# Rolling TensorE's four head rounds of a token mixer into one hardware loop

## The chip, the core and the metric

The kernel runs on one core of a Trainium2 chip. The metric is the device time of one execution in microseconds (us); the kernel before has a median of 1231.42 us over three runs (1231.16 to 1231.68).

## The reference

One layer of a streaming encoder for 1024 prompt frames and 32 sample frames, D_MODEL = 1024, everything in float32:

```
mod = silu(c) @ W_ada + b_ada                    # six rows of 1024
h   = rmsnorm(x) * (1 + scale1) + shift1
proj = h @ W_in                                  # 1024 x 4096: q, k, v, gate of 4 retention heads
                                                 # and q, forget gate, input, gate of 4 HGRN2 heads
o   = chunked linear recurrences of both groups, head norm, swish gate
x   = x + gate1 * (o @ W_out)
x   = x + gate2 * hier_moe(rmsnorm(x) * (1 + scale2) + shift2)   # 16 SwiGLU experts, 2 a token
y   = rmsnorm(x)
```

The four retention heads and the four HGRN2 heads are independent of each other. Their final states are outputs too.

## The kernel before

The program has five phases: condition (x normalised, the modulation), mixers, output (o @ W_out and the router), experts, combine. Each phase is a block in which every engine has its own instruction stream; the streams meet through semaphores only. A matrix product in nearly full float32 is made of three matmuls, high by high, high by low and low by high parts.

The change lies in the mixers phase, in TensorE's stream (`def _(pe)`, line 873). The phase makes R = 4 rounds, one for each pair of a retention head and an HGRN2 head. A round on TensorE is:

- nine "turned pieces" (`turned_piece`, lines 874 to 888, p = 3 to 11): 24 matmuls of 352 columns each, which wait until ScalarE has read the bank (t_read, line 879, and lo_done, line 877);
- then a software pipeline over nine tiles of frames, i = 0 to 10 with NT = 9. Tile 0 of it is the sample's 32 frames (w < P = 128), the others are 128 prompt frames. Step i holds `exponents(i)`, `project(i, 0)`, `scores(i-1)`, `turn_out(i-2)`, `retention_scores(i-1)`, `project(i, 1)` with `turn_log(i+1)` inside it, and `mix(i-1)`; `condition` makes the modulation's later columns at i = 2 and 5;
- in steps 9 and 10 three more pieces (`next_piece`, line 1040) that already belong to the next round's first product, so that ScalarE has work for the next round's start. The last round has none.

Each piece, tile and wait is written out in Python. SyncE, GpSimd, ScalarE and VectorE run the four rounds as a hardware loop (`with act.Fori(0, R) as g`, line 696): semaphores only count up, so the value waited for depends on g and is made by `counts(e, g)` (line 553), which keeps g * m + 4 in registers for a few m. TensorE alone has the four rounds written out (line 890), each wait with a constant:

```
for g in range(R):
    n = {m: g * m + PRIMED for m in (1, 2, 8, 9, 12, 32, 64)}
```

TensorE's sequencer reads the stream in order. A wait rides on the weight load or matmul behind it, or, where there are more waits than one, on a semaphore instruction of its own (EVENT_SEMAPHORE), which the sequencer executes. `carry(e, idle)` (line 144) is such an instruction with an increment of a semaphore that nobody waits for. TensorE's stream in the experts phase is already a hardware loop over 15 experts (line 1795) with branches inside (lines 2158, 2161, 2170).

At a round's end stand `next_piece(2)` (i = 10) and `turn_out(8)` (line 1032, waits for normed_done and out_done, then transposes twice at line 1036); behind them comes piece p = 3 of the next round (line 885), for which ScalarE must have read bank 0 (lines 717 and 718).

Of the kernel before, what the change touches and what calls it, by code (L numbers as in the profile page):

```python
# [27 lines left out]
P = 128  # L28
# [38 lines left out]
PRIMED = 4  # L67
# [74 lines left out]
def carry(e, idle):  # L142

    e.sem_inc(idle, 1)
# [314 lines left out]
def phase_mixers(nc, s):  # L459
# [6 lines left out]
    R = HEADS  # L466
    with ExitStack() as ctx:
# [69 lines left out]
        cleared, idle, fetched = sem("cleared"), sem("idle"), sem("fetched")  # L537
# [15 lines left out]
        def counts(e, g):  # L553

            n = {m: e.snap(g * m + PRIMED) for m in (1, 2, 8, 9, 12, 16, 32, 36, 64, 80)}
            n["round"] = e.snap(g * 1)
            return n
# [315 lines left out]
        def _(pe):  # L873
            def turned_piece(j, c, units, free):

                if c == 0:
                    pe.wait_ge(lo_done, units)
                if free is not None:
                    pe.wait_ge(*free)
                some_frames = pieces[c]  # L880
                for k in range(KD):
                    whi, wlo = high_of(j)[:, k, :], low_of(j)[:, k, :]
                    xhi, xlo = s.h_hi[:, k, some_frames], s.h_lo[:, k, some_frames]
                    out = bank[c][:, 0:PIECE]
                    pe.matmul(out, whi, xhi, start=(k == 0), stop=False)
                    pe.matmul(out, whi, xlo, start=False, stop=False)
                    last = pe.matmul(out, wlo, xhi, start=False, stop=(k == KD - 1))
                last.then_inc(t_done, 1)

            for g in range(R):  # L890
                n = {m: g * m + PRIMED for m in (1, 2, 8, 9, 12, 32, 64)}

                def project(i, half):

# [32 lines left out]
                def turn_log(i):  # L927

                    w = frames(i)
                    if i == 0:  # L930
                        pe.wait_ge(logf_done, n[1] + 1)
                    pe.wait_ge(lfl_done, n[9] + i)
                    pe.wait_ge(ar_done, n[9] + max(i - 1, 0))
                    pe.transpose(ps_tr[0:w, 3, :], log_f[:, at(i):at(i) + w], ident).then_inc(lft_done, 1)

                def exponents(i):

                    w = frames(i)
                    pe.wait_ge(lfl_done, n[9] + (i + 1))
                    pe.wait_ge(exp_done, n[9] + i)  # L940
                    pe.wait_ge(v_done, n[9] + i)
                    pe.wait_ge(masked_done, n[9] + max(i - 1, 0))
                    pe.wait_ge(ahc_done, n[8] + max(i - 2, 0))
                    if i == 0:
                        pe.wait_ge(t_read, n[12] + 12)
                        pe.wait_ge(cleared, 2)
                    front = ps_p[(i + 1) % 2].rearrange("p (c l) -> p c l", l=P)
                    parts = [(ps_cum[:, 0:w], steps[0:w, 8, 0:w]), (ps_d[:, :, 0:w], steps[0:w, 4:8, 0:w])]
                    parts += [(front[:, lo:hi, 0:w], steps[0:w, lo:hi, 0:w])
                              for lo, hi in ([(0, 4)] if w == P else [(0, 1), (3, 4)])]  # L950
                    for out, table in parts:
                        pe.matmul(out, lf_hi[0:w, :], table, start=True, stop=False)
                        last = pe.matmul(out, lf_lo[0:w, :], table, start=False, stop=True)
                    last.then_inc(d_done, 1)

                def scores(i):

                    w = frames(i)
                    pe.wait_ge(rot_done, n[9] + (i + 1))
                    pe.wait_ge(qkt_done, n[9] + i)  # L960
                    pe.wait_ge(kl_done, n[9] + (i + 1))
                    pe.wait_ge(ar_done, n[9] + i)
                    for c in range(2):
                        pe.transpose(ps_tr[:, c, 0:w], rot[0:w, c].rearrange("p a d -> p (a d)"), ident[0:w, 0:w])
                    pe.transpose(ps_tr[0:w, 2, :], k_lv[:, 0, 0:w], ident).then_inc(tr_done, 1)
                    pe.wait_ge(ql_done, n[9] + (i + 1))
                    pe.wait_ge(exp_done, n[9] + min(i + 2, NT))
                    pe.wait_ge(ah_done, n[9] + i)
                    pe.wait_ge(ahc_done, n[8] + max(i - 1, 0))
                    block = lambda j: slice(32 * j, 32 * j + 32)  # L970
                    if w == P:
                        for j in range(2):
                            pe.matmul(wide[block(j), 64:128], k_lv[:, 1, block(j)], q_lv[:, 0, 64:128],
                                      start=True, stop=True)
                    for c in range(SMALL):
                        for j in (2, 3, 0, 1) if w == P else (0,):
                            pe.matmul(lv[block(j), c, :], k_lv[:, 3 + c, block(j)], q_lv[:, 2 + c, block(j)],
                                      start=True, stop=True)
                    if w == P:
                        for j in (2, 0):  # L980
                            pe.matmul(wide[block(j), 32 * j + 32:32 * j + 64], k_lv[:, 2, block(j)],
                                      q_lv[:, 1, block(j + 1)], start=True, stop=True)
                    for j in (3, 2, 1, 0) if w == P else (0,):
                        tok = slice(at(i) + 32 * j, at(i) + 32 * j + 32)
                        last = pe.matmul(lv[block(j), SMALL, :], hk[:, tok], hq[:, tok], start=True, stop=True)
                    last.then_inc(lv_done, 1)

                def retention_scores(i):
                    w = frames(i)
                    pe.wait_ge(qkt_done, n[9] + (i + 1))  # L990
                    pe.wait_ge(ar_done, n[9] + i)
                    pe.matmul(ps_a[0:w, 0:w], k_t[:, 0:w], q_t[:, 0:w], start=True, stop=True).then_inc(ra_done, 1)

                def mix(i):

                    w, b = frames(i), i % 2
                    st = s_pr if i else s_sa
                    pe.wait_ge(v_done, n[9] + (i + 1))
                    pe.wait_ge(kdec_done, n[9] + (i + 1))
                    pe.wait_ge(qd_done, n[9] + (i + 1))  # L1000
                    pe.wait_ge(normed_done, n[9] + i)
                    pe.wait_ge(s_done, n[9] + i)
                    pe.wait_ge(ar_done, n[9] + (i + 1))
                    if i == 0:
                        pe.wait_ge(ss_in, n[32] + 32)
                    pe.matmul(ps_o[0:w, 0, :], a_ret[0:w, 0:w], qkv[0:w, b, 256:384], start=True, stop=(i == 1))
                    if i != 1:
                        pe.matmul(ps_o[0:w, 0, :], qd_t[:, 0:w], st[:, 0, :], start=False, stop=True)
                    pe.matmul(ps_s[:, 0, :], k_dec[0:w, b, :], qkv[0:w, b, 256:384], start=True, stop=True)
                    pe.matmul(ps_s[:, 1, :], hk_dec[0:w, :], qkv[0:w, b, 384:512], start=True, stop=True)  # L1010
                    pe.wait_ge(ah_done, n[9] + (i + 1))
                    if w == P:
                        pe.wait_ge(ahc_done, n[8] + i)
                    last = pe.matmul(ps_o[0:w, 1, :], a_hg[0:w, b, 0:w], qkv[0:w, b, 384:512], start=True, stop=(i == 1))
                    if i != 1:
                        last = pe.matmul(ps_o[0:w, 1, :], q_in[:, b, 0:w], st[:, 1, :], start=False, stop=True)
                    last.then_inc(o_done, 1)
# [12 lines left out]
                def turn_out(i):  # L1030

                    w = frames(i)
                    pe.wait_ge(out_done, n[9] + i)
                    pe.wait_ge(normed_done, n[9] + (i + 1))
                    for c in range(2):
                        last = pe.transpose(ps_ot[:, c, 0:w], normed[0:w, c, :], ident[0:w, 0:w])
                    last.then_inc(ot_done, 1)


                def next_piece(c, free):  # L1040

                    if g < R - 1:
                        turned_piece(0, c, n[8] + 9, free)

                for p in range(3, 12):
# [1351 lines left out]
```

## Time and profile before

| what | value |
|---|---|
| median of three runs | 1231.42 us |
| time of the profiled execution | 1231.16 us |
| its span, first to last instruction | 1229.3 us |
| mean granted TensorE clock | 0.946 of full |
| TensorE (PE) busy | 1092.9 us, 89% |
| VectorE (DVE), ScalarE (ACT) busy | 58%, 49% |
| mixers phase | about 66 to 640 us |
| one round in it (second and third) | 141.7 us |

"PE" is a matmul, "PEld" the load of its weights, which overlaps other matmuls. "PEldq", "ACTq", "SPq" are instructions of a sequencer: register arithmetic (ALU_OP, FUSED_REGOPS), branches, waits, DMA issues. They are not counted as busy. "q8 instruction" is the DMA queue that brings instructions. "issue" as the reason of an idle time says that the engine waited for nothing that the profile shows.

### The profile page before, as it was taken

The page shows a single profiled execution, that of the slowest core. Times are in us where ns is not written, and L with a number is a line of the kernel's source. Part 1 is how long each engine was busy: PE and PEld are TensorE (multiplying, and loading weights), DVE is VectorE, ACT ScalarE, POOL GpSimd, SP SyncE. Part 2 cuts the span into 40 slices and gives each one's busy share as a digit, 9 for nine tenths or more (in the row PEclk, how much of TensorE's full clock was granted, in tenths as well). Part 3 has the DMA queues.
Part 4 walks back from the last instruction along what each step waited for, and adds up shares of the span by engine and source line. Part 5 has one row for each costly group of instructions (what it writes and reads, how often), then busy time and mean ns, then how long its engine had stood idle before and what let it go on. Part 6 is the DMA issues. An engine that isn't in the chain of part 4 may idle for free. (4 is left out here: it accounts for less than half of the span.)

```text
span 1229.3 us, 26353 instructions
## 1 busy us (share of the span) xinstructions
PE 1092.9 (89%) x8820; PEld 896.2 (73%) x8821; DVE 708.3 (58%) x1321; ACT 601.9 (49%) x1226; POOL 106.0 (9%) x237
## 2 busy tenths in 40 slices
PE   4689999999999999999949999549999998999936
PEld 4588788977898778977837878337887776778722
DVE  4623555245632565326645675777996774767538
ACT  5534445334553444534453222156886674767433
POOL 0000000000000000000000011120011001100150
PEclk9799999999999999999969999659999999999968
DMA  8532222141221321223227341469999996989465
GB/s 334 200 92 74 80 83 60 36 140 53 68 70 55 97 79 35 65 74 118 82 64 218 103 155 60 139 201 337 392 393 359 310 332 218 367 314 353 187 245 206
DMA packets 202399, 210.53 MB, mean 171 GB/s; under 512 B 15612, under 2 KB 169076, under 8 KB 202036
## 3 DMA queue, kind: packets, MB, share of 16 engines
q1 hardware_dynamic: 183120, 177.25, 43.3%
q0 software_dynamic: 5712, 18.23, 4.1%
q10 hardware_dynamic: 13492, 13.96, 3.2%
q8 instruction: 58, 0.95, 0.3%
q14 instruction: 17, 0.14, 0.0%
HBM read 185.32 MB, written 24.08 MB: 170 GB/s over the span
## 5 line engine op out<-in xcount | busy, mean ns | idle before, releaser
L2007 DVE TENSOR_TENSOR experts_w_lo<-all_raw_more,experts_w_hi 128x2048 fp32r<-128x2048 f32 x48 | 108.3, 2287 | 7.2 <-ACT experts_w_hi L1888 7.2
L2007 DVE TENSOR_TENSOR experts_w_lo<-all_raw,experts_w_hi 128x2048 fp32r<-128x2048 f32 x48 | 109.5, 2284 | 4.9 <-ACT experts_w_hi L1888 4.9
L910 PE MATMUL early_ps_proj<-mixers_w_hi,early_h_hi 128*128 128x512 f32 x256 | 106.4, 416 | 2.5 <-ACT mixers_decay L743 2.5
L2175 PE MATMUL experts_ps_g<-experts_w_hi,experts_x_hi 128*128 128x512 f32 x256 | 104.8, 409 | 2.3 <-DVE experts_x_lo L2013 2.3
L912 PE MATMUL early_ps_proj<-mixers_w_hi,early_h_lo 128*128 128x512 f32 x256 | 101.3, 396 | 0.0
L2177 PE MATMUL experts_ps_g<-experts_w_hi,experts_x_lo 128*128 128x512 f32 x256 | 101.1, 395 | 0.0
L2176 PE MATMUL experts_ps_g<-experts_w_lo,experts_x_hi 128*128 128x512 f32 x256 | 100.9, 394 | 0.0
L911 PE MATMUL early_ps_proj<-mixers_w_lo,early_h_hi 128*128 128x512 f32 x256 | 100.7, 394 | 0.0
L1184 DVE TENSOR_TENSOR mixers_qd_t<-mixers_turned,early_tables 128x128 f32<-128x128 f32 (+1 forms) x36 | 10.1, 281 | 152.6 <-ACT mixers_turned L791 135.3
L1888 ACT ACTIVATE experts_w_hi<-all_raw 128x2048 fp32r<-128x2048 f32 x48 | 91.5, 1910 | 3.0 <-DMA all_raw<-in_W_up_e_dram 2.1
L1888 ACT ACTIVATE experts_w_hi<-all_raw_more 128x2048 fp32r<-128x2048 f32 x48 | 91.6, 1912 | 1.3 <-DMA all_raw_more<-in_W_up_e_dram 0.7
L1082 DVE TENSOR_TENSOR mixers_w_lo<-all_raw,mixers_w_hi 128x1024 fp32r<-128x1024 f32 x24 | 28.6, 1221 | 74.3 <-ACT mixers_w_hi L693 74.3
L2175 PEld LDWEIGHTS experts_ps_g<-experts_w_hi,experts_x_hi 128*128 128x128 f32 x256 | 48.8, 190 | 14.8 <-issue 4.7
L910 PEld LDWEIGHTS early_ps_proj<-mixers_w_hi,early_h_hi 128*128 128x128 f32 x256 | 48.3, 189 | 14.1 <-issue 3.2
L1513 PE MATMUL output_ps_o<-output_w_lo,output_o_hi 128*128 128x512 f32 (+1 forms) x144 | 58.0, 403 | 0.0
L1512 PE MATMUL output_ps_o<-output_w_hi_in_more,output_o_hi 128*128 128x512 f32 (+1 forms) x108 | 45.7, 423 | 12.5 <-DVE output_o_lo L1543 12.5
L2177 PEld LDWEIGHTS experts_ps_g<-experts_w_hi,experts_x_lo 128*128 128x128 f32 x256 | 48.6, 190 | 10.8
L912 PEld LDWEIGHTS early_ps_proj<-mixers_w_hi,early_h_lo 128*128 128x128 f32 x256 | 48.1, 188 | 11.2
L2176 PEld LDWEIGHTS experts_ps_g<-experts_w_lo,experts_x_hi 128*128 128x128 f32 x256 | 48.8, 191 | 9.1
L911 PEld LDWEIGHTS early_ps_proj<-mixers_w_lo,early_h_hi 128*128 128x128 f32 x256 | 48.5, 190 | 8.6
L2194 PE MATMUL experts_ps_y<-experts_w_hi,experts_h_hi 128*128 128x512 f32 x128 | 52.4, 409 | 0.4 <-DVE experts_h_lo L2041 0.4
L673 POOL TENSOR_TENSOR mixers_norm<-mixers_norm 128x2 f32<-128x2 f32 (+1 forms) x36 | 6.9, 192 | 523.1 <-ACT mixers_mean_sq L774 523.1
(365 smaller groups left out, 2816.9 us busy)
## 6 DMA issues: line engine op xcount, KB each, us to landing
all_raw_more<-in_W_down_e_dram SPq DMA_DIRECT2D x128, 256.0 KB, 6.0
all_raw<-in_W_gate_e_dram SPq DMA_DIRECT2D x96, 256.0 KB, 4.8
all_raw<-in_W_up_e_dram SPq DMA_DIRECT2D x96, 256.0 KB, 5.9
all_raw<-in_W_in_dram SPq DMA_DIRECT2D x32, 512.0 KB, 4.6
all_raw<-in_W_ada_dram SPq DMA_DIRECT2D x32, 512.0 KB, 5.0
condition_w_ada_in<-in_W_ada_dram SPq DMA_DIRECT2D x4, 2048.0 KB, 11.9
all_raw_more<-in_W_gate_e_dram SPq DMA_DIRECT2D x32, 256.0 KB, 7.4
all_raw_more<-in_W_up_e_dram SPq DMA_DIRECT2D x32, 256.0 KB, 7.6
```

The costliest lines, as they stand in the source:

```text
L910: pe.matmul(out, xhi, whi, start=(k == 0), stop=False)
L911: pe.matmul(out, xhi, wlo, start=False, stop=False)
L912: last = pe.matmul(out, xlo, whi, start=False, stop=(k == KD - 1))
L1082: dve.tensor_tensor(low_of(u), raw[:, u % 4], f32(high_of(u)), ALU.subtract).then_inc(lo_done, 1)
L1512: pe.matmul(out, hi, w_hi[k][:, at], start=(k == 0), stop=False)
L1513: pe.matmul(out, hi, w_lo[:, k, at], start=False, stop=False)
L1888: act.activation(w_hi[:, 2 * p:2 * p + 2], raw_pair[p], ACT.Copy).then_inc(hi_done, 1)
L2007: dve.tensor_tensor(w_lo[:, 2 * p:2 * p + 2], raw_pair[p], f32(w_hi[:, 2 * p:2 * p + 2]), ALU.subtract).then_inc(lo_done, 1)
L2175: pe.matmul(out, x_hi[:, k, :], w_hi[:, c, at], start=(k == 0), stop=False)
L2176: pe.matmul(out, x_hi[:, k, :], w_lo[:, c, at], start=False, stop=False)
L2177: ins = pe.matmul(out, x_lo[:, k, :], w_hi[:, c, at], start=False, stop=(k == KD - 1))
L2194: pe.matmul(ps_y[:, m_, :], h_hi[:, f, :], w_hi[:, 8 + f, at], start=(f == 0), stop=False)
```

## The change

TensorE's four written-out rounds become the body of one hardware loop. The counts come from registers. `next_piece` branches on g at run time. In the sample tile (w < P) eight carriers are put in, each behind the waits of its step and ahead of the first small matmul. The matmuls, their order and all other engines stay.

```
-            for g in range(R):
-                n = {m: g * m + PRIMED for m in (1, 2, 8, 9, 12, 32, 64)}
+            with pe.Fori(0, R) as g:
+                n = counts(pe, g)
...
                 def turn_log(i):
...
                     pe.wait_ge(ar_done, n[9] + max(i - 1, 0))
+                    if w < P:
+                        carry(pe, idle)
                     pe.transpose(ps_tr[0:w, 3, :], log_f[:, at(i):at(i) + w], ident).then_inc(lft_done, 1)
...
                     pe.wait_ge(ahc_done, n[8] + max(i - 1, 0))
+                    if w < P:
+                        carry(pe, idle)
                     block = lambda j: slice(32 * j, 32 * j + 32)
...
                     if w == P:
                         pe.wait_ge(ahc_done, n[8] + i)
+                    else:
+                        carry(pe, idle)
                     last = pe.matmul(ps_o[0:w, 1, :], a_hg[0:w, b, 0:w], qkv[0:w, b, 384:512], start=True, stop=(i == 1))
...
                 def next_piece(c, free):
 
-                    if g < R - 1:
+                    with pe.If(g < R - 1):
                         turned_piece(0, c, n[8] + 9, free)
```

The same two lines (`if w < P: carry(pe, idle)`) stand also in `exponents`, ahead of the first transposes of `scores`, in `retention_scores`, at the head of `mix` and in `turn_out`. A step is called for the sample tile once a round.

## Rows read from the trace of the kernel before

**Rows 1.** Page, head: span, then engine, busy us, share, instructions.

```profile
span 1229.3 us, 26353 instructions
PE 1092.9 (89%) x8820; PEld 896.2 (73%) x8821; DVE 708.3 (58%) x1321; ACT 601.9 (49%) x1226; POOL 106.0 (9%) x237
```

**Rows 2.** Busy time by stage: window, length, busy PE PEld DVE ACT POOL, clock, DMA.

```profile
69.60:213.00 143.40, 139.27 (x1364) 121.64 (x1364) 66.83 (x173) 64.72 (x201) 7.23 (x37) 0.99 0.27 79
213.00:354.70 141.70, 137.67 (x1364) 120.08 (x1364) 66.71 (x174) 64.77 (x201) 6.92 (x36) 1.00 0.25 72
354.70:496.40 141.70, 137.67 (x1364) 120.09 (x1364) 66.72 (x174) 64.75 (x201) 6.92 (x36) 1.00 0.25 72
496.40:639.00 142.60, 128.63 (x1292) 110.34 (x1292) 64.87 (x174) 62.09 (x196) 6.92 (x36) 0.96 0.23 72
...
820.00:1190.00 370.00, 347.74 (x2280) 268.21 (x2278) 258.84 (x200) 239.30 (x253) 48.03 (x56) 0.97 0.89 314
```

**Rows 3.** Waits of PE, 213.0 to 354.7 us: us in total, times, longest.

```profile
PE mixers_ps_lv L973 <- issue: 1.3, 2, 0.8
PE mixers_ps_lv L977 <- issue: 0.9, 1, 0.9
PE early_ps_proj L910 <- ACT mixers_decay L743: 0.6, 1, 0.6
PE mixers_ps_o L1006 <- DVE mixers_a_ret L1203: 0.5, 1, 0.5
PE early_ps_proj L885 <- ACT mixers_hk L718: 0.2, 1, 0.2
```

**Rows 4.** Timeline at the end of the second round: start us, us.

```profile
353.27 0.62 ACT L782 ACTIVATE mixers_normed<-mixers_ps_o,mixers_norm 128x128 f32<-128x128 f32 x2
353.78 0.47 ACT L717 ACTIVATE mixers_log_f<-early_ps_proj 128x352 f32<-128x352 f32 x1
354.13 0.47 ACT L718 ACTIVATE mixers_hk<-early_ps_proj 128x352 f32<-128x352 f32 x1
354.22 0.38 PE L1036 MATMUL mixers_ps_ot<-all_consts_sb,mixers_normed 128*128 128x128 f32 x2
354.71 0.19 PEld L885 LDWEIGHTS early_ps_proj<-early_h_hi,mixers_w_hi 128*128 128x128 f32 x1 [0.35 <-issue]
354.74 0.40 PE L885 MATMUL early_ps_proj<-early_h_hi,mixers_w_hi 128*128 128x352 f32 x1
```

**Rows 5.** Line 1795, the experts' loop, on PE: duration ns min/median/max, first and last start.

```profile
L1795 PEldq FUSED_REGOPS  x15: 41/41/46, 816.7 to 1129.3; - x15
L1795 PEldq ALU_OP  x15: 32/32/32, 841.0 to 1151.2; - x15
L1795 PEldq COMPARE_BRANCH  x15: 78/209/238, 841.1 to 1151.3; - x15
```

**Rows 6.** Instruction queue of the DMA in 213.0 to 354.7 us: packets, MB, share.

```profile
q8 instruction: 11, 0.18, 0.6%
```

**Rows 7.** All DMA queues in 860 to 1030 us, in the experts' loop.

```profile
q1 hardware_dynamic: 44187, 50.61, 85.5%
q0 software_dynamic: 1248, 4.33, 6.9%
q10 hardware_dynamic: 1549, 4.59, 6.7%
```

**Rows 8.** Page, DMA issues: KB each, median us from issue to landing.

```profile
mixers_s_sample<-in_state_ret_dram SPq DMA_DIRECT2D x4, 64.0 KB, 3.2
ut_state_ret_sample_dram<-mixers_s_sample ACTq DMA_DIRECT2D x4, 64.0 KB, 1.6
```

**Rows 9.** Timeline of PE at the start of the first round.

```profile
65.79 0.32 PE L333 MATMUL early_ps_d<-early_h_hi,early_w_lo 128*128 128x352 f32 x1
...
69.60 0.40 PE L885 MATMUL early_ps_proj<-early_h_hi,mixers_w_hi 128*128 128x352 f32 x1 [3.49 <-ACT mixers_hk L718]
...
73.30 0.32 PE L886 MATMUL early_ps_proj<-early_h_lo,mixers_w_hi 128*128 128x352 f32 x1
73.46 0.33 PE L887 MATMUL early_ps_proj<-early_h_hi,mixers_w_lo 128*128 128x352 f32 x1
```

**Rows 10.** One line each: register operations of ACT, waits that PE's sequencer executes.

```profile
L730 ACTq ALU_OP  x36: 35/35/35, 94.6 to 608.6; - x36
L713 ACTq ALU_OP  x44: 35/35/44, 68.6 to 527.6; - x44
L942 PEldq EVENT_SEMAPHORE  x32: 51/1832/2102, 109.7 to 609.5; - x32
L969 PEldq EVENT_SEMAPHORE  x36: 51/2999/4018, 111.6 to 623.4; - x36
```

**Rows 11.** Waits of PE, 60 to 640 us, all four rounds.

```profile
PE mixers_ps_lv L973 <- issue: 4.8, 7, 0.8
PE mixers_ps_lv L977 <- issue: 3.7, 4, 0.9
```

More of the change, by code:

```diff
@@ L888, in turned_piece @@
                 last.then_inc(t_done, 1)
-            for g in range(R):
-                n = {m: g * m + PRIMED for m in (1, 2, 8, 9, 12, 32, 64)}
+            with pe.Fori(0, R) as g:
+                n = counts(pe, g)
                 def project(i, half):
@@ L933, in turn_log @@
                     pe.wait_ge(ar_done, n[9] + max(i - 1, 0))
+                    if w < P:
+                        carry(pe, idle)
                     pe.transpose(ps_tr[0:w, 3, :], log_f[:, at(i):at(i) + w], ident).then_inc(lft_done, 1)
@@ L946, in exponents @@
                         pe.wait_ge(cleared, 2)
+                    if w < P:
+                        carry(pe, idle)
                     front = ps_p[(i + 1) % 2].rearrange("p (c l) -> p c l", l=P)
@@ L962, in scores @@
                     pe.wait_ge(ar_done, n[9] + i)
+                    if w < P:
+                        carry(pe, idle)
                     for c in range(2):
@@ L969, in scores @@
                     pe.wait_ge(ahc_done, n[8] + max(i - 1, 0))
+                    if w < P:
+                        carry(pe, idle)
                     block = lambda j: slice(32 * j, 32 * j + 32)
@@ L991, in retention_scores @@
                     pe.wait_ge(ar_done, n[9] + i)
+                    if w < P:
+                        carry(pe, idle)
                     pe.matmul(ps_a[0:w, 0:w], k_t[:, 0:w], q_t[:, 0:w], start=True, stop=True).then_inc(ra_done, 1)
@@ L1005, in mix @@
                         pe.wait_ge(ss_in, n[32] + 32)
+                    if w < P:
+                        carry(pe, idle)
                     pe.matmul(ps_o[0:w, 0, :], a_ret[0:w, 0:w], qkv[0:w, b, 256:384], start=True, stop=(i == 1))
@@ L1013, in mix @@
                         pe.wait_ge(ahc_done, n[8] + i)
+                    else:
+                        carry(pe, idle)
                     last = pe.matmul(ps_o[0:w, 1, :], a_hg[0:w, b, 0:w], qkv[0:w, b, 384:512], start=True, stop=(i == 1))
@@ L1034, in turn_out @@
                     pe.wait_ge(normed_done, n[9] + (i + 1))
+                    if w < P:
+                        carry(pe, idle)
                     for c in range(2):
@@ L1040, in next_piece @@
                 def next_piece(c, free):
-                    if g < R - 1:
+                    with pe.If(g < R - 1):
                         turned_piece(0, c, n[8] + 9, free)
```

## The prediction

> **What bounds the kernel now.** First the page's head: TensorE is busy 89% of the span, the next engine 58% [rows 1]. An average over the phases does not say what a change in one phase is worth, so the second view is busy time by stage, with windows laid from the first piece of a round to the first piece of the next. The second and third rounds take 141.70 us each, and matmuls fill 137.67 us of it at a granted clock of 1.00 (2.4 GHz) [rows 2]. The reader is to see that a round is TensorE's own length: 4.0 us are left over. The third view, TensorE's waits in one such round, names only small ones, none above 0.9 us, and some of them are put down to "issue" [rows 3]. So whatever holds TensorE's stream back in these rounds is paid nearly one to one, and the change touches nothing but this stream. The fourth view is the timeline at a round's end; the fifth, the one loop that TensorE already runs, in the experts; the sixth, the queue that brings its instructions.
>
> **What the change removes and adds.** Matmuls, weight loads, data and their order are the same, as are the other engines' streams. Four things are new, all in TensorE's sequencer.
>
> *1. The back edge, three times.* At the end of the second round ScalarE finishes the last normed tile at 353.27 + 0.62 = 353.89. TensorE transposes it (L1036) from 354.22 to 354.60. ScalarE then reads bank 0 and ends at 354.60, and the next weight load, of piece 3, starts at 354.71 [rows 4]. The sequencer has therefore nothing to do between about 353.95, when normed_done lets it push line 1036, and 354.6, when t_read comes. This 0.65 us is the cover of the back edge. The same pair of waits ends every round, since they are ScalarE's path and not TensorE's.
>
> What must fit into it: one increment of g (32 ns), one branch (median 209 ns), one product for the new g (41 ns), as in the experts' loop [rows 5], and a product or two for the first counts waited for. Those of ScalarE last 35 ns each [rows 10]; I allow 0.1 us for each with its gap, since the increment and the branch of rows 5 start 841.0 and 841.1. Sum: 0.3 + 0.3 = 0.6 us. That just fits, so the instructions of the back edge themselves cost 0 to 0.3 us an edge.
>
> What doesn't fit is the code. A round brings 11 packets of 0.18 / 11 MB, 16 KB, through the instruction queue [rows 6]: the body of the loop is eleven of them long, and a backward branch at its end goes to code that was read eleven packets ago. In the experts' loop no instruction packet comes in 170 us [rows 7], so that body stays on the chip; but one iteration there has 285 weight loads and matmuls (2,280 matmuls and as many loads over 16 experts, the last row of [rows 2]), against 2 x 1,364 = 2,728 in a round [rows 2], so it tells only that about one tenth of a round is kept. No row shows a branch to code that is not there. Its price is bounded below by nothing, if it is there, and above by a demand fetch: the packet itself takes 0.6% x 16 x 141.7 / 11 = 1.2 us [rows 6], and the nearest transfers whose whole way from issue to landing is known take 1.6 us out of the chip's memory and 3.2 us into it [rows 8]. I take that it is not there, since nothing suggests that ten times the experts' body is kept, and price it at 2.4 us, the middle of the two. The sequencer then reaches piece 3 at 353.95 + 0.6 + 2.4 = 356.95 instead of 354.71: 2.2 us late, three times: **6.7 us**. Ends of this term: nothing, and with 3.2 us of fetch 3 x (0.6 + 3.2 - 0.76) = 9.1 us.
>
> The Trainium skill, "Runtime: NRT & Kernel Launch", section "Instruction fetch mechanics", says that TensorE's instruction memory holds 2048 instructions in blocks of 256, that prefetch is purely sequential, and that a taken branch to a page outside what is held forces a DMA fetch before execution goes on. The block agrees with the rows (2,728 instructions and some waits in 11 packets); that the branch stalls no row of this case shows. By that rule all three edges pay, by rival A none.
>
> Late next is piece 3 and all that follows on TensorE. ScalarE and VectorE wait for TensorE in these pieces, so the delay is not made up: the waits of rows 3 are short turns between two engines inside one tile, which shift as a whole. The first loop entry costs nothing: TensorE waits 3.49 us for ScalarE there [rows 9].
>
> *2. Registers in place of constants.* ScalarE's loop shows what that brings: line 730, one value for each tile, is computed 36 times, 9 a round, though it is waited for in many places, and line 713 44 times [rows 10]. TensorE needs, a round, some 9 values of n[9], 9 of n[8], 12 of n[12] and 5 others: 35 operations. 15 lie in the pieces, in front of 24 matmuls of 0.16 us each. The other 20 lie in the tiles. There the sequencer stands at line 942 for 1.8 us and at line 969 for 3.0 us in the median, in nearly every tile [rows 10], so what comes ahead of these waits is covered; what comes right behind the short matmuls of line 977 is not, as the "issue" waits of rows 3 show that the queue is empty there. Bounds: 0, and 20 x 0.15 = 3.0 us a round. I take 0.2 us.
>
> *3. Eight carriers a round*, 51 ns each as line 942 at its shortest [rows 10]. They stand in the one tile of 32 frames. A wait that rode on a matmul now holds the sequencer, and behind it queue the rest of that step's small matmuls and the next projection. Where the wait comes last and late (the 0.9 us before L977 [rows 3]) the matmul starts a push later. Bounds 0 and 8 x 0.15 = 1.2; I take 0.2 us a round.
>
> *4. Three branches in `next_piece`*, 0.07 to 0.2 us by [rows 5]. The first and third stand behind queued matmuls (the third behind the twelve of `mix`); the second stands behind the short ones of `scores`. 0.1 us a round; bounds 0 and 0.6. In the last round the branches are taken and skip code; TensorE is idle there anyway, for 142.6 - 128.63 us [rows 2], waiting for the last tile's chain.
>
> Parts 2 to 4: 4 x 0.5 = **2.0 us**, bounds 0 and 4 x 4.8 = 19.
>
> **Sum.** 6.7 + 2.0 = 8.7 us. The profiled execution took 1231.16 us, 1.9 us more than its span, and lies 0.3 us under the median of the three. Against the median: 1231.4 + 8.7 = **1240.1 us**.
>
> **Rivals.**
> A. *The body's start is still on the chip, or comes early enough.* For it: the experts' loop turns without a packet [rows 7], and the cover of 0.65 us takes the branch. Against: eleven packets a round. It gives 3 x 0.1 + 2.0 = 2.3 us, 1233.7, and down to 1231.7 if parts 2 to 4 are hidden too. The instruction queue would then bring fewer than 11 packets a round.
> B. *The stall is long enough to cost the clock as well.* Before the first round TensorE stood for 3.49 us, and the following 13 intervals of 352 columns took 73.30 - 69.60 = 3.70 us where 0.16 each, 2.1 us, is usual [rows 9]: the granted clock was the lower level (1.2 GHz), and 1.6 us were lost on top. A fetch of 4 us would give an idle time of 3.8 us and 5.4 us lost an edge: 16.2 + 2.0 gives 1249.6. For it: nothing bounds a demand fetch from above but the 3.2 us of rows 8, and more than one packet may be needed in turn. Against: idle times up to 0.9 us in the rounds left the clock at 1.00 [rows 2, 3]; between 0.9 and 3.49 us no row decides.
> C. *The sequencer is the bound inside the tiles.* Each exposed operation adds 0.1 to 0.15 us; with the upper bounds of parts 2 to 4 the sum is 6.7 + 19, 1257. Against: the long stands at lines 942 and 969.
> D. *Faster.* If the "issue" waits of rows 3 are a want of instructions, because each round's code must be brought while the pieces run, and the loop keeps it, then 1.3 + 0.9 us a round vanish in three rounds: 6.6 us less, against 2.3 of overhead: 1227.1. It decides from the point where the queue brings no packet in rounds 2 to 4. Against: the wait before line 977 comes four times in four rounds, 3.7 us in all and 0.9 us at the longest [rows 11], so it does not depend on where a packet happens to fall; it stands behind line 969, so it is a semaphore that came late.
>
> **Chances.** Forecast, a fetch of 1.5 to 3.2 us an edge and little in the tiles, 1235 to 1246: 0.55. A, 1231.7 to 1233.7: 0.15. B, or C in part, 1246 to 1257: 0.24. D: 0.06. From no change, a measurement of this kernel can tell about 0.2%, 2.5 us: faster (below 1228.9) 0.06, the same 0.15, slower (above 1233.9) 0.79. The range leaves out D and the far part of B and C: 1232 to 1252.
>
> **What would show each step.** Right: TensorE idle 2 to 3 us before line 885 at three round ends, rounds 2 and 3 at about 144.5 us in place of 141.7, 11 to 13 instruction packets a round, and one of them in the gap itself; about 40 register operations of PE's sequencer a round; the clock at 1.00 throughout. Wrong, rival A: idle before L885 as now, 0.2 us, and packets gone. Rival B: a stretch at half clock behind each gap. Rival C: "issue" idle before lines 973, 977, 992 and 1036 grown by over 0.3 us a tile. The largest uncertainty is a duration that no row here shows, the branch to absent code.

## The result, and the profile after

The changed kernel takes 1251.28 us (median of 4 executions, 1248.06 to 1254.07); the kernel before, run beside it, takes 1231.55 us (1231.16 to 1233.06). The ratio is 1.0163 with an interval of 1.0144 to 1.0181: 19.7 us slower, against 8.7 us forecast. The time lies inside the predicted range, near its upper end.

The page's head for the kernel after. It answers to [rows 1]: the instructions do the same work, TensorE is 6.7 us longer busy, the span 22.5 us longer.

```profile
span 1251.8 us, 26501 instructions
PE 1099.6 (88%) x8820; PEld 902.6 (72%) x8821; DVE 708.2 (57%) x1321; ACT 601.5 (48%) x1226; POOL 109.2 (9%) x237
```

Busy time by stage for the kernel after, with windows laid as in [rows 2], from the first piece of a round to the first piece of the next (window, length, busy PE PEld DVE ACT POOL, clock, DMA share, GB/s).

```profile
218.60:365.00 146.40, 139.25 (x1364) 121.64 (x1364) 66.76 (x176) 64.87 (x201) 6.91 (x36) 0.99 0.24 70
365.00:511.50 146.50, 139.36 (x1364) 121.78 (x1364) 66.65 (x176) 64.73 (x201) 6.92 (x36) 0.99 0.24 70
```

A round now takes 146.4 us in place of 141.70, and holds 1.6 us more of matmul time for the same 1,364 matmuls. The rest, 3.1 us, is idle. Where it is idle the waits of TensorE in the first of these two windows tell (us in total, times, longest).

```profile
PE early_ps_proj L885 <- issue: 3.2, 1, 3.2
PE mixers_ps_lv L981 <- issue: 1.3, 2, 0.8
PE mixers_ps_lv L985 <- issue: 0.9, 1, 0.9
PE early_ps_proj L910 <- ACT mixers_decay L743: 0.6, 1, 0.6
PE mixers_ps_o L1018 <- DVE mixers_a_ret L1219: 0.5, 1, 0.5
```

L981, L985 and L1018 are what L973, L977 and L1006 were. Against [rows 3] four of the five rows keep their totals to the tenth. Only the wait before L885, the first piece of a round, has grown, from 0.2 to 3.2 us, and its reason is now "issue": no engine is waited for. Inside the tiles the loop costs nothing that these rows can show.

The loop's own line, L890, among the instructions of TensorE's sequencer (duration ns min/median/max, first and last start us).

```profile
L890 PEldq FUSED_REGOPS  x4: 50/50/50, 69.3 to 511.4; - x4
L890 PEldq ALU_OP  x4: 36/36/36, 215.1 to 652.4; - x4
L890 PEldq COMPARE_BRANCH  x4: 76/3348/3442, 215.2 to 652.5; - x4
```

The increment takes 36 ns, as priced. The branch that is not taken, at the loop's end, takes 76 ns. The three taken ones stand for some 3.4 us each, where the same kind of branch in the experts' loop takes 209 ns [rows 5]. At the first edge it starts at 215.2; the piece starts at 218.78.

The timeline at the end of the second round, the counterpart of [rows 4] (start us, us), from the last transposes on, and on until the clock is back.

```profile
361.53 0.38 PE L1052 MATMUL mixers_ps_ot<-all_consts_sb,mixers_normed 128*128 128x128 f32 x2
...
365.17 0.42 PE L885 MATMUL early_ps_proj<-early_h_hi,mixers_w_hi 128*128 128x352 f32 x1 [3.26 <-issue]
365.43 0.32 PE L886 MATMUL early_ps_proj<-early_h_lo,mixers_w_hi 128*128 128x352 f32 x1
...
366.75 0.50 PE L887 MATMUL early_ps_proj<-early_h_hi,mixers_w_lo 128*128 128x352 f32 x1
367.04 0.50 PE L885 MATMUL early_ps_proj<-early_h_hi,mixers_w_hi 128*128 128x352 f32 x1
...
369.68 0.34 PE L885 MATMUL early_ps_proj<-early_h_hi,mixers_w_hi 128*128 128x352 f32 x1
369.87 0.32 PE L886 MATMUL early_ps_proj<-early_h_lo,mixers_w_hi 128*128 128x352 f32 x1
```

Two losses are to be seen. The first is the idle time, 3.26 us, where [rows 4] have 354.74 - 354.60 = 0.14. The second comes one microsecond after the restart: from 366.3 to 369.7 the matmuls follow each other by 0.29 us in place of 0.16, the granted clock being the lower level (1.2 GHz). The 18 intervals from 365.17 to 369.68 take 4.51 us; at 0.16 each they would take 2.9. So 1.6 us go here, as at the start of the first round [rows 9], and 3.1 + 1.6 = 4.7 us is the whole growth of the round.

Last, the instruction queue of the DMA in three stretches of the kernel after: 215.2 to 216.1 us has no packet, 217.3 to 218.6 has none, and 216.1 to 217.3 has this one.

```profile
q8 instruction: 1, 0.02, 5.0%
```

The record of this packet runs from 216.2 to 217.1. So the branch stands 1 us before a packet starts, the packet takes 5.0% x 16 x 1.2 = 0.96 us, and after its end the branch stands for 1.4 us more. The transfer is less than a third of the stand. From one first piece to the next the queue brings 13 packets where [rows 6] have 11.

**Where the 22.5 us of the two profiles lie.** The table is read from the timelines: for each kernel the length of each step in us, up to the first piece of the mixers, the mixers up to the first matmul of the output, the output, the wait for the experts' input, the first expert from the transposes of its rows to its first down projection, and the rest. The last three columns are runs described below.

| step | before | after | again | one_turn | two_turns |
|---|---|---|---|---|---|
| to the first piece | 69.6 | 72.2 | 69.9 | 71.1 | 70.2 |
| mixers | 575.9 | 589.8 | 591.1 | 576.4 | 586.8 |
| output | 153.2 | 152.7 | 156.3 | 153.0 | 151.3 |
| experts' input | 16.1 | 19.8 | 16.1 | 19.5 | 19.1 |
| first expert's rows to its first down projection | 22.5 | 24.3 | 25.1 | 22.4 | 25.1 |
| rest | 392.1 | 393.1 | 394.8 | 390.9 | 390.8 |
| span | 1229.3 | 1251.8 | 1253.3 | 1233.4 | 1243.4 |

The mixers hold 14 of the 22.5. The step to the first piece and the experts' input differ by 2 to 4 us between executions of kernels that are the same up to that point or in that step, so nothing of the change is read from them. The first expert's step is longer by 1.8 and 2.6 us in the two profiled executions of the changed kernel, and that has a place of its own. There TensorE skips, by a branch, a loop that the expert doesn't need; the branch jumps over that loop's code, of which the trace of the kernel before records 222 instructions the one time that it is made (1024.6 to 1037.5 us). It is line 2124 before, 2140 after. The row before, then the row after.

```profile
L2124 PEldq COMPARE_BRANCH  x16: 65/204/372, 816.2 to 1146.0; - x16
```

```profile
L2140 PEldq COMPARE_BRANCH  x16: 65/204/2798, 835.9 to 1168.5; - x16
```

One of the 16 takes 2.8 us. TensorE's wait there, from 850 to 860 us, is new:

```profile
PE experts_ps_y L2210 <- issue: 1.7, 1, 1.7
```

The instruction queue of the DMA brings a packet in that gap (855 to 858.6 us), as it does at the edges:

```profile
q8 instruction: 1, 0.02, 1.5%
```

This code was not changed.

### The profile page after: what moved, and what is told of

It reads as the page before. It is cut to its first block and busy times, and to the rows that moved or that the text cites. A ratio compares the mean times of both kernels' runs of the same rounds, so it can differ in the third digit from the quotient of the medians.

```text
span 1251.8 us, 26501 instructions
## 1 busy us (share of the span) xinstructions
PE 1099.6 (88%) x8820; PEld 902.6 (72%) x8821; DVE 708.2 (57%) x1321; ACT 601.5 (48%) x1226; POOL 109.2 (9%) x237
## 5 line engine op out<-in xcount | busy, mean ns | idle before, releaser
L1200 DVE TENSOR_TENSOR mixers_qd_t<-mixers_turned,early_tables 128x128 f32<-128x128 f32 (+1 forms) x36 | 10.1, 281 | 152.7 <-ACT mixers_turned L791 135.3
L885 PE MATMUL early_ps_proj<-early_h_hi,mixers_w_hi 128*128 128x352 f32 x128 | 44.4, 347 | 13.0 <-issue 9.6
```

## The experiments

Eight kernels, in two groups of four; each group shares 17 executions of the kernel before (median 1233.02 us in the first, 1233.43 us in the second).

**again.** The changed kernel itself, no edit.

> The changed kernel once more, for a second profile. In the first one the four rounds hold 14.0 us of the 22.5 us by which the span grew (three round ends of 4.7 us); 2.6 us more lie ahead of the first round and 6 us behind the last, in phases whose code is the same. Theory 1 (the three branches are the cost, the rest is accident of one execution): the rounds repeat to 0.1 us, the 2.6 and 6 us come out otherwise. Theory 2 (the shorter code of TensorE's stream lies otherwise in its instruction blocks, and phases ahead and behind pay for it each time): both repeat to about 1 us. The median is 1251 us under both.

1254.0 us (1249.48 to 1255.08, 5), ratio 1.0161 (1.0138 to 1.0183). The three branches stood 3.32, 3.70 and 3.81 us, the idle times were 3.21, 3.60 and 3.68 us, and the experts' branch stood once for 4.19 us. So the size of a stand differs from one execution to the next; that it stands does not. The instruction packets in these three stands took 0.94, 1.31 and 1.39 us, with 1.0 us before each and 1.4 us after it, so the difference is the packet's own time. Against what was expected, the rounds didn't repeat to 0.1 us: the mixers are 15.2 us over the kernel before, in place of 14.0. The 2.6 us ahead of the first round didn't come again (0.3 us here), while the first expert's step did.

**one_turn.** The body is written out four times, and each loop makes one turn. No branch back is taken.

```
-            with pe.Fori(0, R) as g:
+            for turn in range(R):
+              with pe.Fori(turn, turn + 1) as g:
```

> Four loops of one turn each in a row: registers, carriers and run-time branches as in the changed kernel, but the branch at the end of each body is never taken, so all code is read in order. Theory A (a branch to code that is no longer on the chip costs 3.1 us idle and 1.6 us at the lower clock, three times): no stand of 3 us before piece 3, the rounds at 141.7 to 142.0 us, the mixers 14 us shorter than changed, the time 1232 to 1237. Rival (register operations and carriers cost about as much as the branch): rounds at 143 us or more, the time above 1240.

1235.51 us (1232.94 to 1239.76, 12), ratio 1.0026 (1.0009 to 1.0043). Busy time by stage, second and third round of this kernel:

```profile
214.80:356.60 141.80, 137.76 (x1365) 120.14 (x1365) 66.68 (x175) 64.91 (x201) 6.97 (x36) 1.00 0.25 72
356.60:498.30 141.70, 137.38 (x1364) 119.99 (x1364) 66.63 (x174) 64.41 (x200) 6.97 (x36) 1.00 0.24 72
```

The rounds have the lengths of [rows 2] again, with the clock at 1.00, and of the mixers' 14 us 0.5 are left. But more than the branch back is gone. In a loop of one turn the value of g is known when the program is built, and the counts became constants again. The changed kernel has these rows for a count of the tiles and for the branches of `next_piece`:

```profile
L941 PEldq ALU_OP  x36: 32/32/32, 109.7 to 626.1; - x36
L1058 PEldq COMPARE_BRANCH  x12: 65/68/248, 197.5 to 646.3; - x12
```

one_turn has neither. Its second round holds one ALU_OP, one MOVE and one branch, all of the loop itself, where the changed kernel's holds 38 register operations and four branches; the 32 carriers are there. So this run shows that the carriers are nearly free and that the 14 us go with the branch back and the registers together, not which of the two; two_turns, next, separates them. In the median this kernel is 2.5 us above the one before, 1 to 5 us by the interval; the rounds don't hold that, and where it is the profile does not say.

**two_turns.** The body twice, each loop turning twice: two branches back in place of three.

```
-            with pe.Fori(0, R) as g:
+            for turn in (0, 2):
+              with pe.Fori(turn, turn + 2) as g:
```

> Two loops of two turns each: two branches backward instead of three, all else the same. Theory A: the cost goes by the edge, 2 x 4.7 = 9.4 us in the mixers instead of 14.0; round ends 1 and 3 stand for 3.2 us, round end 2 does not; the time is 4.7 us under the changed one, about 1246. Rival (the body as a whole is the cost, for instance by its register work): the same time as changed.

1244.87 us (1241.17 to 1250.18, 6), ratio 1.0095 (1.0071 to 1.0119). The mixers are 10.9 us longer than before, 5.5 us for each of two edges. The branches stood 3.90 us (at 213.3 us) and 3.52 us (at 502.0 us), with idle times of 3.7 and 3.4 us. The clock after the two, in a windows view of this kernel:

```profile
217.60:221.40 3.80, 3.80 (x15) 3.80 (x16) 1.50 (x2) 0.73 (x1) 0.00 (x0) 0.55 0.47 132
504.40:511.20 6.80, 5.45 (x19) 5.46 (x20) 3.31 (x4) 2.51 (x3) 0.00 (x0) 0.50 0.49 138
```

It stays low for 3.4 us after the first edge and for 6.8 us after the second (0.50 over the whole window), and this is why the shorter stand was no cheaper. The boundary between the two loops, from the end of round 2 to round 3, is not a branch back and shows no idle time. So the cost goes with the branches back, not with the number of bodies.

The third round of this kernel has no branch back ahead of it and, up to its last step, none in it, yet there it makes 34 of the changed kernel's 38 register operations and two of its three branches of `next_piece`. First the window from its first piece to the third `next_piece`, then the same stretch of the kernel before, then the row of the tiles' count:

```profile
360.70:491.70 131.00, 127.60 (x1299) 110.37 (x1299) 62.77 (x164) 58.80 (x183) 6.19 (x32) 1.00 0.25 72
```

```profile
354.70:485.70 131.00, 127.53 (x1299) 110.39 (x1299) 62.82 (x164) 58.71 (x183) 6.15 (x32) 1.00 0.25 72
```

```profile
L942 PEldq ALU_OP  x9: 32/32/32, 396.5 to 473.7; - x9
```

The same 1,299 matmuls take the same 131.0 us. So registers, carriers and the branches of `next_piece`, which aren't taken here, cost nothing that shows, and the 14 us are those of the branch back.

**rotated.** The last transposes of a round go to the head of the next turn, so that the branch is met before the sequencer pushes them and not behind them.

```
+                with pe.If(g > 0):
+                    last_turn_out(n[9])
...
-                    if i >= 2:
+                    if 2 <= i <= NT:
                         turn_out(i - 2)
...
+            last_turn_out(9 * R + PRIMED)
```

> The loop is turned by one step: the last tile's two transposes stand at the head of the next turn, behind a run-time test that g is over 0, and once behind the loop, so that the branch backward is reached while the 24 matmuls of the last piece are queued (3.8 us of work). Theory A: the branch still takes 3.4 us, but TensorE stands for under 0.8 us at a round end and the clock stays at 2.4 GHz; the mixers lose 0 to 2 us in all instead of 14, the time is 1232 to 1239. Rival (the sequencer can't branch ahead of matmuls that are still queued, or the queue holds too few of them): the stand stays near 3 us and the time near 1250.

1246.55 us (1244.35 to 1252.88, 6), ratio 1.011 (1.0089 to 1.0131). This missed: it was to come within a few us of the kernel before. The branches back stood longer here, 4.89, 4.82 and 5.20 us, and the matmuls queued ahead of them went on for 2.9 us of that. The waits of TensorE in the mixers of this kernel begin with:

```profile
PE mixers_ps_ot L895 <- issue: 7.7, 3, 2.8
```

Three idle times of 2.5 to 2.8 us stayed. After the first and the third the clock fell again, after the second it did not:

```profile
218.60:222.40 3.80, 3.80 (x16) 3.80 (x15) 3.72 (x4) 1.04 (x1) 0.00 (x0) 0.55 0.11 35
364.50:368.50 4.00, 4.00 (x27) 4.00 (x26) 3.78 (x4) 1.46 (x2) 0.00 (x0) 1.00 0.11 34
508.70:512.50 3.80, 3.80 (x16) 3.80 (x15) 3.68 (x5) 1.14 (x1) 0.00 (x0) 0.55 0.11 35
```

Why the stands are longer can be seen in the DMA queues. The packet with the instructions starts 2.5, 2.5 and 2.9 us after the branch, and not 1.0 us after it; what follows it is 1.4 us as before. In the time before it the other queues are full, as here from 211.7 to 214.2 us, while at the edges of deep_edge, next, the DMA is nearly idle and the packet starts after 0.9 to 1.0 us:

```profile
q1 hardware_dynamic: 981, 0.50, 68.4%
```

That the packet waits behind this data fits all three edges, but no run changes the traffic alone, so it is not shown. The order of the work alone does not pay for the edge; the cover has to be longer than the stand.

**deep_edge.** The branch is moved into the middle of the pieces: pieces 3 to 6 of the next round are issued ahead of it, so that dense matmuls lie in TensorE's queue when it is taken.

```
+            pieces_of_round(3, 7, PRIMED, PRIMED)
             with pe.Fori(0, R) as g:
...
-                for p in range(3, 12):
+                for p in range(7, 12):
...
+                with pe.If(g < R - 1):
+                    pieces_of_round(3, 7, n[8] + 8, n[12] + 12)
```

> The loop is turned further: the first four of the nine turned pieces of the next round (p = 3 to 6) are made at the end of the turn, and once ahead of the loop, so that the branch backward stands inside 36 matmul triples in a row, where the sequencer is ahead by as many matmuls as its queue holds. In the kernel turned by one step the branch stood 4.8 to 5.2 us and began 2.9 us before the queue ran dry. Theory A (the stand is a fetch, and can be covered): about 32 queued matmuls of 0.16 us are 5.1 us of cover, so TensorE stands 0 to 0.5 us an edge and the clock stays up; the time is that of the four one-turn loops, 1235, 1233 to 1238. Rival (the branch waits for the queue to drain, so that no amount of queued work covers it): 3 us or more idle at each edge and a time near 1250.

1238.21 us (1234.05 to 1240.3, 12), ratio 1.0031 (1.0016 to 1.0046). The loop's line in this kernel is L896:

```profile
L896 PEldq COMPARE_BRANCH  x4: 76/3344/3802, 228.2 to 642.1; - x4
```

The branches stand as long as they did, but TensorE works through it. The timeline at the first edge, the longest stand:

```profile
230.80 0.32 PE L887 MATMUL early_ps_proj<-early_h_hi,mixers_w_lo 128*128 128x352 f32 x1
232.19 0.42 PE L885 MATMUL early_ps_proj<-early_h_hi,mixers_w_hi 128*128 128x352 f32 x1 [1.06 <-ACT mixers_gate L722]
```

The branch starts at 228.2 and stands 3.8 us; matmuls that were issued before it go on until 231.12, so 2.9 us of it are covered, and 1.06 us of idle time are left. At the two other edges 0.66 and 0.55 us are. (The row names ScalarE as releaser; it had long been done.) Four pieces are 15 us of matmuls, yet only 2.9 us of them, 17 matmuls with their weight loads, lay in the queue, at all three edges here and at all three of rotated. About 32 and 5.1 us had been expected. The cover is what the queue holds, not what the program puts ahead of the branch. The clock over ten microseconds from each branch:

```profile
228.00:238.00 10.00, 8.94 (x56) 8.66 (x55) 2.36 (x2) 2.64 (x4) 0.00 (x0) 1.00 0.02 3
371.00:381.00 10.00, 9.34 (x59) 9.06 (x58) 2.36 (x2) 2.78 (x4) 0.00 (x0) 1.00 0.01 3
514.00:524.00 10.00, 9.45 (x59) 9.17 (x58) 2.36 (x2) 2.50 (x4) 0.00 (x0) 1.00 0.01 3
```

The stand is the same and the loop is the same; of the mixers' 14 us only 4.0 are left, 2.3 of them as the three idle times; where the other 1.7 lie is not known. The median is 4.8 us over the kernel before, 0.2 us above the range expected, and the idle times are above the expected 0 to 0.5 us. This tells the stand apart from everything else a loop brings, and shows both parts of its price: the idle time shrinks by what is covered, and with 1.06 us or less of it the clock stayed up.

**pad80.** The kernel before, with 80 increments of a semaphore that nobody waits for, behind the rounds. It has no loop around the rounds. The theory that the experts' branch stands because of where its target falls in the instruction stream expects it here; the theory that the loop causes it does not.

```
+            for _ in range(80):
+                carry(pe, idle)
```

> The kernel before with 80 more semaphore increments in TensorE's stream, behind the last round, where TensorE stands for 9.2 us anyway (80 x 0.1 us = 8.4 us). They move all later code of this stream by 80 instructions. Theory (the branch of the experts' phase at line 2124 of the kernel before, which skips 361 instructions, stands when its target lies two fetches on and not when it lies one on; it stood 2.8 and 4.2 us in the changed kernel and 2.1 us in the turned one, and 0.37 us before): it now stands 2 to 4 us once, and the time is 1.5 to 3 us over before. Rival (these stands come from what TensorE's loop left behind, not from the place of the code): 0.4 us as before, and the same time within 1 us.

1245.7 us (1243.39 to 1247.66, 5), ratio 1.0106 (1.0088 to 1.0125), where 1.5 to 3 us were expected: a miss in the time, whose larger part is the padding itself. The 80 increments were not hidden: TensorE's idle time before the first matmul of the output is 18.1 us here, 9.2 us before, and the mixers' step is 9 us longer. The branch came out as expected:

```profile
L2126 PEldq COMPARE_BRANCH  x16: 65/204/3049, 827.3 to 1158.1; - x16
```

and with it the wait:

```profile
PE experts_ps_y L2196 <- issue: 2.0, 1, 2.0
```

One of 16 stands 3.05 us, in code that is the same as before, and the first expert's step is 2.5 us longer. So such a stand needs no loop: adding 80 instructions 200 us earlier is enough. (The expectation speaks of 361 skipped instructions; the trace records 222.)

**body_9 and body_5.** How long may the body be? Both leave work out. body_9 makes one matmul of three in the pieces and projections. body_5 also leaves out every second k in the pieces, all but two k in the conditioning and in the sample's projection, and joins the matmuls of the levels. Counted in TensorE's program, the body has about 2,900 instructions in the changed kernel, 2,257 in body_9 and 1,345 in body_5; the traces record 2,893, 2,253 and 1,344 in a round. Their totals say nothing about the edge; only the branch and the queue are read.

```
-                    pe.matmul(out, whi, xhi, start=(k == 0), stop=False)
-                    pe.matmul(out, whi, xlo, start=False, stop=False)
-                    last = pe.matmul(out, wlo, xhi, start=False, stop=(k == KD - 1))
+                    last = pe.matmul(out, whi, xhi, start=(k == 0), stop=(k == KD - 1))
```

> The changed kernel with the two low products of each three left out in the pieces and projections of the rounds, so that outputs are of lower precision: the body of the loop shrinks from 2,900 to 2,257 instructions, some 9 fetches long. Theory A with all of about 2,048 instructions kept: the branch backward still stands for 3 us or more, and each round brings instruction packets. Rival (any branch backward of this kind stands, whatever the body's length): the same here; the smaller body beside it tells the two apart.

> As the one before, and further work left out (every second k of the pieces, six of eight k of the modulation's and the sample's columns, one matmul in place of five small levels), so that outputs are wrong: the body is 1,345 instructions, some 5 fetches long. Theory A (what counts is whether the target is still on the chip): the branch backward takes 0.1 to 0.3 us, rounds 2 to 4 bring no instruction packet, and no stand of 3 us precedes piece 3. Rival (a branch backward itself stands): 3.3 us again.

One execution of each was made, of 1145.9 and 1145.39 us. The loop's line in body_9, then the instruction queue from 72 to 640 us:

```profile
L888 PEldq COMPARE_BRANCH  x4: 76/3876/5030, 185.0 to 547.1; - x4
```

```profile
q8 instruction: 45, 0.74, 0.6%
```

The same two in body_5:

```profile
L888 PEldq COMPARE_BRANCH  x4: 76/212/225, 186.2 to 534.9; - x4
```

```profile
q8 instruction: 9, 0.15, 0.1%
```

With 2,257 instructions all three branches stand, 3.8 to 5.0 us. With 1,345 none does: they take 0.21 to 0.23 us, and the queue falls silent: five of the 9 packets come in the first round and four behind the last branch back, and from 180 to 545 us, with all three edges in it, there is none. So it is not the branch, and not the loop, that costs: it is that the head of the body is no longer on the chip. The border lies between 1,345 and 2,257 instructions.

The Trainium skill, "Runtime: NRT & Kernel Launch", section "Instruction fetch mechanics", gives TensorE 2048 instructions of instruction memory, and says that a taken branch whose target isn't in the current 2-page window forces a DMA fetch of the target page before execution can continue. The traces agree with the 2048, which lies between the two bodies, and with the fetch: at the first edge of the changed kernel a packet of 0.96 us arrives inside the stand of the branch. They differ from a window of two pages, a page being 256 instructions there: the 1,345 instructions of body_5 are more than five of them, and the branches back to their head brought no packet. Here the measurement decides.

## Why the prediction was wrong in size

**The direction and the place were right.** The rows of the kernel before said that TensorE's stream is paid nearly one to one in the rounds and that the edge would be paid before line 885; that the head of the body would not be on the chip was taken from its length, and body_5 and body_9 bear it out. After the change the idle time is there and nowhere else in the rounds, the rounds are longer by just what the edge costs, and rounds without an edge (one_turn, the third of two_turns) have their old length. One reading on the way was off: 285 instructions are what an expert's turn makes on average, not what its loop holds. Between two branches of line 1795, 1007.5 to 1041.9 us, the trace records 576, so a fifth of a round, not a tenth, was known to be kept. That alone decided nothing for a body of 2,900.

**The step that failed is part 1, the term of 6.7 us for the back edge.** It came out at 14.0 us, 4.7 us an edge in place of 2.2, beyond the term's own upper end of 9.1 us. Two things in it were wrong.

*The stand.* A demand fetch was priced at 2.4 us, the middle between two kinds of transfer [rows 8], and bounded above by 3.2 us. The branch, whose own 0.2 us were priced apart, stood for some 3.4 us in the changed kernel's profile and for 3.3 to 3.8 us when it was run again, 3.8 to 5.0 us in body_9, 4.8 to 5.2 us in rotated. So the upper bound was none: the landing time of a data transfer doesn't bound an instruction fetch, which at the first edge took 1.0 us before the packet, 0.96 us for it and 1.4 us behind it. The cover of 0.65 us and the instructions' own 0.6 us held: branch start 215.2, plus 3.35, plus 0.2 us for the product and waits, is 218.75, against 218.78 for the piece.

*The clock.* The forecast let it stay at 1.00 throughout. It fell at all three edges and took 1.6 us each. This was rival B, which priced a fetch of 4 us: idle 3.8 us and 1.6 us of clock. Its mechanism is what happened, with the idle time at 3.2 us, and its price of 16.2 us for the edges is nearer to 14.0 than the forecast's 6.7. It had been given 0.24, with part of C, against 0.55. The row that should have weighed more is [rows 9]: it already showed that 3.49 us of idle time is followed by the lower clock. And "between 0.9 and 3.49 us no row decides" was true, but the forecast of 2.2 us idle then put the clock's part at nothing without a row for it. The runs put points in between: idle times of 2.48 and 2.78 us brought the clock down, one of 2.46 us did not, 1.06 us did not. With the 2.2 us forecast it might thus have stayed up; no run has an idle time of that length.

**Parts 2 to 4, the 2.0 us of registers, carriers and branches,** cost nothing that shows in the rounds: the waits inside the tiles keep their totals, and two_turns' third round has its old length with them. The count of register operations was right (38 a round in the sequencer, 35 forecast), and they lie under the long waits at the lines that were 942 and 969, as the prediction said. Rival C falls with that. The 2.5 us by which one_turn is slower in the median are near this term's size, but one_turn has neither the registers nor the branches, so it doesn't confirm it.

**Rival A, the body resident,** falls for this body: no packets went away. It holds for body_5, with the half of the body's length. **Rival D, faster,** falls too: the "issue" waits inside the tiles are the same with 11 packets, with 13, and without edges.

**Not in the prediction at all** was the experts' branch. It costs 1.8 to 2.6 us of the first expert's step. The argument that the change touches only the rounds' code was right for the work and wrong for the addresses: after a change of the code's length, other branches' targets fall differently against what the chip has read. pad80 shows the same stand without any loop; that it is the position that decides is the reading that fits, and which positions are bad was not tried.

**The sum.** 14.0 us for the edges and 1.8 to 2.6 us for the experts' branch make 15.8 to 16.6 of the 19.7 us between the medians. The rest, 3 to 4 us, is left open. That the time still fell inside the predicted range owes nothing to the forecast's own sum: the range was drawn wide enough for part of rivals B and C. one_turn has 2.5 us without either cause; but single executions of the kernel before spread over 8 us (1227.87 to 1236.19), so one profile of each doesn't find it.

## What to carry to other kernels

A loop around a long body of TensorE code costs a demand fetch at each turn once the body no longer fits on the chip (one of 1,345 instructions did here, one of 2,257 didn't), and the stand was 3.3 to 5.2 us here where a resident target took 0.2: count the instructions of the body first, and if it is too long, put the branch behind dense, long matmuls, so that a full queue (2.9 us here) covers most of it, and look at what data the DMA moves at that moment. Price any stall of TensorE with the clock that it may cost behind it: 3.1 us of idle time became 4.7. And a change of code length can lengthen a branch elsewhere, so look at the longest branch of each line, not at its median. Last, a loop of one turn is no stand-in for a loop: in one_turn the registers and branches that it was to keep had become constants, and only another kernel could separate them from the branch back.

## What the runs showed of the hardware

- Of a branch's stand of 3.32 us at the first edge the packet of 16 KB took 0.96 us; 1.0 us passed before it and 1.4 us after it. Over 17 stands of branches back the time after the packet was 1.3 to 1.7 us. The time before it was 0.9 to 1.1 us in 14 of them and 2.5 to 2.9 us in the three of rotated, where the data queues were busy. The stand of 5.03 us in body_9 held two packets, the longer of 2.2 us.
- A branch forward over 222 recorded instructions, 204 ns in the median, stood 2.8, 4.2, 3.05, 5.4, 2.1 and 4.6 us in after, again, pad80, two_turns, rotated and body_9, once in 16 takings each, and at most 0.37 us before, 0.34 in one_turn, 0.36 in deep_edge and 0.23 in body_5.
- The matmuls that are queued ahead go on while the sequencer stands in a branch: the queue held 17 matmuls of 352 columns, 2.9 us, at six edges, so that a stand of 3.8 us left 1.06 us of idle time.
- After each of eight idle times of 3.2 to 3.7 us (after, again, two_turns) the granted clock was at the lower level. It fell 0.2 to 1.5 us after the matmuls had started again in seven of them and stayed low for 3.4 us; in the eighth it fell 1.4 us before the restart and stayed low for 6.8 us.
